# One batch of context products instead of two, three loads spread over three steps, a transposition one step later

## The chip, the cores and the metric

The kernel runs on one core of a Trainium2 chip. A core has a tensor engine (PE in the profile, its weight loads apart as PEld), a vector engine (DVE), a scalar engine (ACT), GpSimd (POOL) and a queue engine for transfers (SP). They run side by side and wait for one another on semaphores. Transfers are issued by SP, ACT or POOL. The metric is the device time of one execution, 2389.86 us before the change (median of three runs, 2388.6 to 2394.87).

## The reference

One layer of a diffusion trunk for 128 context tokens and 1024 latent tokens of width 1024. Three parts matter here.

```python
h = rmsnorm(x, norm1) * (1.0 + sc1) + sh1        # sh, sc, g: six rows of SiLU(cond) @ w_ada + b_ada
...                                               # branch A (conv) gives ya, branch B (recurrence) gives yb
mix = jnp.dot(jax.nn.sigmoid(ga) * ya + jax.nn.sigmoid(gb) * yb, w_o)
x = x + g1 * mix
h2 = rmsnorm(x, norm2) * (1.0 + sc2) + sh2
# expert choice: each of 16 experts takes its best 128 latent and its best 16 context tokens
top_w, top_idx = lax.top_k(jnp.swapaxes(aff, 1, 2), cap)
xs = h2[bidx, top_idx]
hid = jax.nn.silu(xs @ w_g[e]) * (xs @ w_u[e])
ys = (hid @ w_d[e]) * top_w
x = x + g2 * scatter_add(ys)                      # then the final rmsnorm
```

## The kernel before

The program runs in stages. Two of them are touched.

**The merge stage** (about 1209 to 1442 us) multiplies the two branches by their output matrices. `merge_tensor` takes 48 steps, p = 0 for branch A and p = 1 for branch B, each a 128-row block of weights by a chunk of 384 tokens. Between the steps, at the numbers in `MOD_STEPS` (the first are 4, 7, 10, 12, 14, 16, 18, 21), PE also makes the modulation rows b (`mod_rows`, L772), from a slice `AM` of `w_ada` of 1 MB. There is one `AM` buffer: SP loads slice b (`mod_weights`, L662) when the rows of b - 1 are made (`am_mm`). SP's program is one list (`merge_sync`): weight blocks (`wload`, L222), the slices AM, and at b == 8 the three chunks of branch B's operand (`OBL_FULL`, L733, 1.5 MB each). The operand is first used in p = 1.

**The expert stage** (about 1599 us to the end) goes through the experts' three matrices in the order gate 0, up 0, gate 1, down 0, up 1, gate 2, down 1, up 2 and so on. Each matrix comes in four chunks of 1 MB, numbered q; a chunk's turn is a slot. `WF` has eight chunk buffers, so chunk q goes into the buffer of q - 8; SP loads it (L590) when that chunk's context products are through (`ctx_used`) and its low half is made (`l_made`). ACT rounds each chunk to `WH` (`high`, L2441), DVE makes the rest `WL` (`low`, L2540), both three slots ahead, into rings of five.

On PE a slot is twelve matmuls of 128 by 512 for the latent rows: eight with WH (L2383), four with WL (L2389). After the fourth slot of a matrix come that matrix's context products (L2404): 32 f32 matmuls with 16 columns of weights each, four side by side in the array, straight from the four chunks in `WF`. A record count of 64 in the profile is 32 of them. Results of gate, up and down for the context stand in PS[6], PS[7] and PS[7], up and down in halves of one bank.

Around the slots of expert e:

- `numbers(e)` on DVE reads the token numbers that PE counted (`places`, L2327 and L2329), from the one-hot tile OH (`one_hot`, L2518), and writes the row indices IDX.
- `fetch(e)` on POOL gathers the rows with two indirect transfers: XG (latent, L2287) and XC (context, L2289). `rows_t(e)` on PE transposes them (L2339, L2343); ACT and DVE split them (`rows_high`, `rows_low`).
- `sigmoid` on ACT and `silu` on DVE make SiLU of the gate; `rows_t(e + 1)` waits for `silu(e)` or an earlier one, as its banks hold the gate until then.
- `hidden` multiplies gate and up, `hidden_t` on PE transposes the product (L2351).
- `results(e)` on DVE weighs the down product (YC, YS) and stands in DVE's order at the first up slot of e + 1; `add_rows(e)` on POOL adds them into x1 (L2297, L2299). After the last of these SP loads x1 for the final norm (L2272).

A gate's first slot waits until `numbers` of the next expert has made its indices:

```python
if e:
    pe.wait_ge(xl_made, 3 * e + 3)
    pe.wait_ge(idx_made, 2 * min(e + 1, LAST) + 2)
```

Of the kernel before, what the change touches and what calls it, by code (L numbers as in the profile page):

```python
# [9 lines left out]
AX = mybir.AxisListType  # L10
# [18 lines left out]
NE = 16  # L29
CAP_L = 2 * TL * P // NE  # L30
CAP_C = 2 * P // NE
# [11 lines left out]
C_IOTA = C_MK + 2 * P  # L43
# [42 lines left out]
def trunk(nc, x_prompt, x_sample, state, cond, c_ctx, w_ada, b_ada, norm1, w_in, conv_w, conv_b,  # L86
# [3 lines left out]
    with ctx:  # L90
# [22 lines left out]
        ob_d = scratch("ob_d", [D, T])  # L113
# [12 lines left out]
        CST = keep("CST", [P, C_END])  # L126
# [573 lines left out]
        def merge_sync(sp):  # L700
# [18 lines left out]
                for b in range(4, NB):  # L719
                    if b < 8:  # L720
                        sp.wait_ge(m_product, b + 5)
                        if b == 6:
                            sp.wait_ge(am_mm, 3)
                            mod_weights(sp, 3)
                    else:
                        if b == 8:
                            sp.wait_ge(am_mm, 4)
                            mod_weights(sp, 4)
                            sp.wait_ge(y0_kept, 2)
                            sp.wait_ge(m_product, 4)  # L730
                            for n in range(NCH):
                                cols = slice(n * CH, (n + 1) * CH)
                                sp.dma_start(OBL_FULL[:, :, cols],  # L733
                                             ob_d.rearrange("(k p) t -> p k t", p=P)[:, :, cols]) \
                                  .then_inc(ch_in[NCH + n], 16)
# [927 lines left out]
        POST = mx("POST", [P, TN, NE + 1])  # L1663
# [574 lines left out]
        def at(kind, e, kp):  # L2238

            return ORDER_W.index((kind, e, kp))  # L2240
# [9 lines left out]
        def done(eng, kind, e):  # L2250

            eng.wait_ge(used, at(kind, e, 3) + 1)
            eng.wait_ge(ctx_used, at(kind, e, 3) + 1)

        with nc.Block() as block:
# [25 lines left out]
            def _(pool):  # L2281
                def fetch(e):

                    pool.wait_ge(idx_made, 2 * e + 2)
                    if e:
                        pool.wait_ge(x_t, 3 * e)
                    pool.indirect_dma_start(XG[:], None, h2_d, bass.IndirectOffsetOnAxis(IDX[:, 0, e:e + 1], 0)) \  # L2287
                        .then_inc(xg_in, 16)
                    pool.indirect_dma_start(XC[:], None, h2_quarters,  # L2289
                                            bass.IndirectOffsetOnAxis(IDX[:, 2, e:e + 1], 0)) \  # L2290
                        .then_inc(xg_in, 16)
# [30 lines left out]
            def _(pe):  # L2322
# [23 lines left out]
                def hidden_t(e):  # L2346
# [8 lines left out]
                        ins = nc.tensor.transpose(PS[7][:, c * P:(c + 1) * P], SGC[:, c * P:(c + 1) * P], IDENT)  # L2355
                    ins.then_inc(hid_t, 1)

                def slot(q):
                    kind, e, kp = ORDER_W[q]
                    bank = {"g": 0, "u": 2, "d": 4}[kind]  # L2360
                    ctx_out = {"g": PS[6][:, 0:GW], "u": PS[7][:, 0:GW], "d": PS[7][:, GW:2 * GW]}[kind]
# [29 lines left out]
                    ins.then_inc(used, 1)  # L2391
                    if q == 3:
                        pe.wait_ge(idx_made, 4)
                    ctx_at = 1 if (kind, e) == ("u", LAST) else 3
                    if kp == ctx_at:
                        if kind == "u" and e:
                            pe.wait_ge(ys_made, 3 * e - 2)
                        if ctx_at < 3:
                            pe.wait_ge(h_made, q - kp + 4)
                        for c in range(4):  # L2400
                            for k in (2 * c, 2 * c + 1):
                                lhs = (HC if kind == "d" else XCT[:, e % 2])[:, k % 2, 32 * c:32 * c + CAP_C]
                                for j in range(4):
                                    ins = nc.tensor.matmul(ctx_out[32 * j:32 * j + CAP_C, :], lhs,  # L2404
                                                           WF[:, (q - kp + c) % 8, k % 2, GW * j:GW * j + GW],
                                                           start=(k == 0), stop=(k == KT - 1))
                            ins.then_inc(ctx_used, 1)
# [104 lines left out]
            def _(dve):  # L2512
                def one_hot(e):
                    if e:
                        dve.wait_ge(place, e)
                    for t in range(TN):
                        iota = CST[:, C_IOTA:C_IOTA + P] if t < TL else CX[:, 0:P]
                        ins = nc.vector.tensor_scalar(OH[:, t], iota, POST[:, t, e:e + 1], None, ALU.is_equal)  # L2518
                    ins.then_inc(oh_made, 1)

                def numbers(e):
                    dve.wait_ge(place, e + 1)
                    for i, c in ((0, 384), (1, 392)):
                        nc.vector.tensor_reduce(TW[:, i, e:e + 1], PS[6][:, c + 2:c + 5], AX.X, ALU.add)
                        ins = nc.vector.tensor_scalar(IDX[:, i, e:e + 1], PS[6][:, c:c + 1], PS[6][:, c + 1:c + 2],
                                                      None, ALU.add)
                    ins.then_inc(idx_made, 1)
                    if e == LAST:
                        nc.vector.tensor_scalar(TOKF[:], PS[6][:, 392:393], PS[6][:, 393:394], None, ALU.add)
                    nc.vector.tensor_scalar(TOK4[:], PS[6][:, 392:393], PS[6][:, 393:394], 4.0,  # L2530
                                            ALU.add, ALU.mult).then_inc(tok4, 1)
                    dve.wait_ge(tok4, e + 1)
                    nc.vector.tensor_tensor(IDX[:, 2, e:e + 1], TOK4[:], CX[:, P:P + 1], ALU.add).then_inc(idx_made, 1)

# [142 lines left out]
```

## Time and profile before

| | value |
|---|---|
| runs | 2389.86 us (2388.6 to 2394.87) |
| profiled execution, its own time | 2389.91 us |
| its span, first to last instruction | 2387.9 us |
| PE busy | 2275.7 us, 95% |
| DVE busy | 1403.2 us, 59% |
| ACT busy | 1140.9 us, 48% |
| POOL busy | 466.2 us, 20% |
| mean transfer rate | 158 GB/s over the span |

A timeline row gives start, length, engine, line, operation, out <- in, tile, count, and in brackets the idle time ahead of it with what ended it. A merged row starts with its first instruction. A row of the view by stretches gives the busy time and, in brackets, the count of each engine, then the granted PE clock as a share of 2.4 GHz, the busy share of the transfer engines and their rate.

### The profile page before, as it was taken

What the parts mean: (1) busy time and instruction counts of PE and PEld (TensorE: products, weight loads), DVE (VectorE), ACT (ScalarE), POOL (GpSimd) and SP (SyncE); (2) the same over time, 40 slices, a digit from 0 to 9 for tenths busy, and PEclk for the clock granted to TensorE, in tenths of its full rate; (3) what the DMA queues carried; (4) which work ended last, traced back from release to release, by engine and by line L of the source; (5) the groups of instructions that cost most, each with busy time, mean ns of one, the idle gap of its engine ahead of it and who ended that gap; (6) DMA issues with size and microseconds to landing.
All of it is one profiled execution on the core that took longest, in us unless ns stands there. A gap on an engine that the chain in (4) does not pass through costs nothing. (4 is left out here: it accounts for less than half of the span.)

```text
span 2387.9 us, 46012 instructions
## 1 busy us (share of the span) xinstructions
PE 2275.7 (95%) x18050; PEld 2024.2 (85%) x18050; DVE 1403.2 (59%) x2762; ACT 1140.9 (48%) x1860; POOL 466.2 (20%) x600
## 2 busy tenths in 40 slices
PE   5899999999999999999999998949999999999996
PEld 4899999999999999999998997836777777777774
DVE  4563545636455463545642424487887787788766
ACT  5545445444554545445431203325555665666564
POOL 0110112102021210112110112422232232223212
PEclk8999999999999999999999999969999999999997
DMA  7112121120212112121257644445888888888877
GB/s 270 30 49 77 33 81 38 58 67 29 88 38 67 52 47 74 33 81 38 87 181 251 219 128 145 155 163 223 293 292 298 296 309 304 295 295 292 304 293 266
DMA packets 230795, 378.38 MB, mean 158 GB/s; under 512 B 12391, under 2 KB 162231, under 8 KB 230622
## 3 DMA queue, kind: packets, MB, share of 16 engines
q1 hardware_dynamic: 215812, 330.77, 38.7%
q0 software_dynamic: 14640, 44.97, 7.0%
q8 instruction: 143, 2.34, 0.4%
q14 instruction: 30, 0.25, 0.0%
q10 hardware_dynamic: 170, 0.05, 0.0%
HBM read 331.28 MB, written 44.60 MB: 157 GB/s over the span
## 5 line engine op out<-in xcount | busy, mean ns | idle before, releaser
L1034 PE MATMUL bank<-HT,W 128*128 128x384 f32 x5760 | 1042.4, 338 | 12.0 <-ACT HT L312 7.7
L1034 PEld LDWEIGHTS bank<-HT,W 128*128 128x128 f32 x5760 | 997.2, 188 | 14.7 <-issue 8.2
L2540 DVE TENSOR_TENSOR WL<-WF,WH 128x2048 fp32r<-128x2048 f32 x192 | 433.8, 2287 | 152.5 <-ACT WH L2441 152.4
L2441 ACT ACTIVATE WH<-WF 128x2048 fp32r<-128x2048 f32 x192 | 358.0, 1916 | 205.1 <-DMA WF<-in_w_e_down_dram 129.3
L2297 POOL DMA_INDIRECT x_d<-YS,IDX x15 | 86.3, 5752 | 504.2 <-DVE YS L2578 504.2
L2383 PE MATMUL bank<-WH,XH 128*128 128x512 f32 x512 | 167.9, 409 | 0.0
L2383 PE MATMUL bank<-WH,XL 128*128 128x512 f32 x512 | 159.6, 393 | 0.0
L804 PE MATMUL bank<-YO,W 128*128 128x384 f32 x864 | 158.8, 339 | 0.4 <-DVE YO L862 0.3
L804 PEld LDWEIGHTS bank<-YO,W 128*128 128x128 f32 x864 | 150.9, 190 | 3.1 <-DVE YO L862 0.7
L1615 POOL TENSOR_TENSOR KH<-X 128x256 f32<-128x256 f32 x32 | 26.5, 837 | 575.3 <-DVE X L1382 404.8
L2389 PE MATMUL bank<-WL,XH 128*128 128x512 f32 x512 | 137.0, 389 | 0.0
L1367 DVE TENSOR_TENSOR W<-W_FULL,W 128x1024 fp32r<-128x1024 f32 x80 | 98.1, 1227 | 34.4 <-ACT W L1174 34.4
L2404 PE MATMUL bank<-WF,XCT 128*16 128x256 f32 x2048 | 116.7, 380 | 0.0
L2383 PEld LDWEIGHTS bank<-WH,XL 128*128 128x128 f32 x512 | 97.3, 190 | 21.6
L2383 PEld LDWEIGHTS bank<-WH,XH 128*128 128x128 f32 x512 | 91.3, 190 | 28.3 <-issue 13.6
L2389 PEld LDWEIGHTS bank<-WL,XH 128*128 128x128 f32 x512 | 96.2, 188 | 20.1
L2404 PEld LDWEIGHTS bank<-WF,XCT 128*16 128x16 f32 x2048 | 56.6, 97 | 55.6 <-issue 11.3
L1374 DVE TENSOR_SCALAR KK<-ZS,CWP 128x384 f32<-128x384 f32 x48 | 23.0, 479 | 136.7 <-ACT ZS L1189 136.6
L1482 DVE TENSOR_SCALAR ON<-bank,RST 128x128 f32<-128x128 f32 x72 | 25.2, 350 | 117.9 <-ACT RST L1301 117.8
L1270 ACT ACTIVATE QR<-bank 128x384 f32<-128x384 f32 x48 | 23.6, 491 | 131.8 <-PE bank L1034 131.8
L1174 ACT ACTIVATE W<-W_FULL 128x1024 fp32r<-128x1024 f32 x80 | 83.7, 1047 | 0.0
L2383 PE MATMUL bank<-WH,HH 128*128 128x512 f32 x256 | 82.1, 402 | 1.5 <-ACT HC L2459 1.5
(309 smaller groups left out, 3339.1 us busy)
## 6 DMA issues: line engine op xcount, KB each, us to landing
WF<-in_w_e_gate_dram SPq DMA_DIRECT2D x64, 1024.0 KB, 8.1
WF<-in_w_e_up_dram SPq DMA_DIRECT2D x64, 1024.0 KB, 8.0
WF<-in_w_e_down_dram SPq DMA_DIRECT2D x64, 1024.0 KB, 9.9
W_FULL<-in_w_in_dram SPq DMA_DIRECT2D x80, 512.0 KB, 3.8
AM<-in_w_ada_dram SPq DMA_DIRECT2D x16, 1024.0 KB, 5.8
sg_d<-QR SPq DMA_DIRECT2D x48, 192.0 KB, 1.9
GL<-sg_d POOLq DMA_DIRECT2D x48, 192.0 KB, 3.9
AW<-in_w_ada_dram SPq DMA_DIRECT2D x4, 2048.0 KB, 17.7
```

Source lines behind the costliest of these rows:

```text
L804: ins = nc.tensor.matmul(PS[j % 4][:, 0:CH], W[:, m, a, k, :], rhs, start=(i == 0 and k == 0), stop=(i == 2 and k == KT - 1))
L1034: ins = nc.tensor.matmul(bank[:, 0:CH], W[:, slot, a, k, :], HT[:, b, k, at * CH:(at + 1) * CH], start=(i == 0 and k == 0), stop=(i == 2 a ...
L1174: nc.scalar.activation(W[:, slot, 0], W_FULL[:, slot, 1], ACT.Copy).then_inc(w_hi, 1)
L1367: nc.vector.tensor_tensor(W[:, slot, 1], W_FULL[:, slot, 1], W[:, slot, 0].bitcast(F32), ALU.subtract).then_inc(w_lo, 1)
L1482: nc.vector.tensor_scalar(ON[:, t % 2], PS[2 + t % 2][:, 0:P], RST[:], None, ALU.mult) \
L1615: nc.gpsimd.tensor_tensor(KH[:, k % 2, 0], xs[:, :, P:XW].to_broadcast([P, 2, P]), xs[:, :, 1:XW], ALU.subtract).then_inc(kh_diff, 1)
L2297: pool.indirect_dma_start(x1_d, bass.IndirectOffsetOnAxis(IDX[:, 0, e:e + 1], 0), YS[:], None, compute_op=ALU.add).then_inc(y_out, 16)
L2383: nc.tensor.matmul(PS[bank + h][:], part[:, k, :], WH[:, q % NR_, kk, 512 * h:512 * h + 512], start=(k == 0 and part is hi_), stop=False)
L2389: ins = nc.tensor.matmul(PS[bank + h][:], hi_[:, k, :], WL[:, q % NR_, kk, 512 * h:512 * h + 512], start=False, stop=(k == KT - 1))
L2404: ins = nc.tensor.matmul(ctx_out[32 * j:32 * j + CAP_C, :], lhs, WF[:, (q - kp + c) % 8, k % 2, GW * j:GW * j + GW], start=(k == 0), stop= ...
L2441: nc.scalar.activation(WH[:, q % NR_], WF[:, q % 8], ACT.Copy).then_inc(h_made, 1)
L2540: nc.vector.tensor_tensor(WL[:, q % NR_], WF[:, q % 8], WH[:, q % NR_].bitcast(F32), ALU.subtract).then_inc(l_made, 1)
```

## The change

1. SP issues the first chunk of `OBL_FULL` at b = 8, the second at b = 9, the third at b = 10, each ahead of that step's AM slice.
2. The context products move into a function `context`. Those of up e + 1 come straight after those of down e, ahead of the four up slots, and wait there until all four up chunks have landed. The wait of PE for `ys_made` ahead of them goes; `results(e)` instead waits until they are through. In the last expert they stood after the second up slot.
3. For e = 0, `rows_t(1)` comes after the third up slot instead of the second, and `places(2)` after the fourth (behind the context products) instead of the third.
4. `numbers` writes the index of the latent rows first and signals it; `fetch` starts the XG gather on that signal and waits for the second only ahead of XC. An index that nothing reads is no longer written.
5. `one_hot` compares all eight latent tiles in one tensor_tensor of 128 by 1024 with two operands in SBUF, in place of eight tensor_scalar of 128 by 128.

```diff
-                            for n in range(NCH):
-                                cols = slice(n * CH, (n + 1) * CH)
-                                sp.dma_start(OBL_FULL[:, :, cols], ...).then_inc(ch_in[NCH + n], 16)
+                        if b < 8 + NCH:
+                            n = b - 8
+                            cols = slice(n * CH, (n + 1) * CH)
+                            sp.dma_start(OBL_FULL[:, :, cols], ...).then_inc(ch_in[NCH + n], 16)
                         sp.wait_ge(am_mm, b - 3)
                         mod_weights(sp, b - 3)
...
-                    pool.wait_ge(idx_made, 2 * e + 2)
+                    pool.wait_ge(idx_made, 2 * e + 1)
...
+                    pool.wait_ge(idx_made, 2 * e + 2)
                     pool.indirect_dma_start(XC[:], None, h2_quarters, ...)
...
+                def context(kind, e, first):
+                    ctx_out = {"g": PS[6][:, 0:GW], "u": PS[7][:, 0:GW], "d": PS[7][:, GW:2 * GW]}[kind]
+                    for c in range(4):
+                        if kind == "u" and e:
+                            pe.wait_ge(we_in[(first + c) % 8], 16 * ((first + c) // 8 + 1))
+                        for k in (2 * c, 2 * c + 1):
+                            ...
+                        ins.then_inc(ctx_used, 1)
...
-                    ctx_at = 1 if (kind, e) == ("u", LAST) else 3
-                    if kp == ctx_at:
-                        if kind == "u" and e:
-                            pe.wait_ge(ys_made, 3 * e - 2)
-                        ...
+                    if kp == 3 and (kind != "u" or e == 0):
+                        context(kind, e, q - 3)
+                    if kp == 3 and kind == "d" and e < LAST:
+                        context("u", e + 1, q + 1)
...
-                    if kp == 1 and kind == "u" and e < LAST:
+                    if kp == (1 if e else 2) and kind == "u" and e < LAST:
                         rows_t(e + 1)
-                    if kp == 2 and kind == "u" and e + 2 < NE:
+                    if kp == (2 if e else 3) and kind == "u" and e + 2 < NE:
...
-                    for t in range(TN):
-                        iota = CST[:, C_IOTA:C_IOTA + P] if t < TL else CX[:, 0:P]
-                        ins = nc.vector.tensor_scalar(OH[:, t], iota, POST[:, t, e:e + 1], None, ALU.is_equal)
+                    nc.vector.tensor_tensor(OH[:, 0:TL], CST[...].unsqueeze(1).to_broadcast([P, TL, P]),
+                                            POST[:, 0:TL, e:e + 1].to_broadcast([P, TL, P]), ALU.is_equal)
...
                 def results(e):
                     done(dve, "d", e)
+                    dve.wait_ge(ctx_used, at("u", e + 1, 3) + 1)
```

SP's list in the merge stage, from the AM slice 4 on, before (AM is the slice of w_ada, OBL_FULL branch B's operand, W_FULL a weight block):

```order
L662 DMA AM<-in_w_ada_dram 128x8x256
L733 DMA OBL_FULL<-ob_d 128x8x384 x3
L662 DMA AM<-in_w_ada_dram 128x8x256
L222 DMA W_FULL<-in_w_out_b_dram 128x8x128
L662 DMA AM<-in_w_ada_dram 128x8x256
L222 DMA W_FULL<-in_w_out_b_dram 128x8x128
```

and the same place now:

```order
L662 DMA AM<-in_w_ada_dram 128x8x256
L734 DMA OBL_FULL<-ob_d 128x8x384
L662 DMA AM<-in_w_ada_dram 128x8x256
L222 DMA W_FULL<-in_w_out_b_dram 128x8x128
L734 DMA OBL_FULL<-ob_d 128x8x384
L662 DMA AM<-in_w_ada_dram 128x8x256
L222 DMA W_FULL<-in_w_out_b_dram 128x8x128
L734 DMA OBL_FULL<-ob_d 128x8x384
```

One chunk instead of three stands between the AM slices 4 and 5; the other two stand ahead of slices 6 and 7.

PE's list at the end of down 0 and the start of up 1, before (HC and XCT are the context rows of down and of gate and up, XH and HH the rounded latent rows):

```order
L2389 MATMUL bank<-WL,HH 128x512 x4
L2404 MATMUL bank<-WF,HC 16x256 x32
L2383 MATMUL bank<-WH,XH 128x512 x2
L2383 MATMUL bank<-WH,XL_14485 128x512 x2
L2383 MATMUL bank<-WH,XH 128x512 x2
```

and now:

```order
L2404 MATMUL bank<-WL,HH 128x512 x4
L2369 MATMUL bank<-WF,HC 16x256 x32
L2369 MATMUL bank<-WF,XCT 16x256 x32
L2398 MATMUL bank<-WH,XH 128x512 x2
L2398 MATMUL bank<-WH,XL_14485 128x512 x2
```

The 32 products with XCT came from behind the fourth up slot, where the next gate's first slot now follows the up slots directly.

DVE's list at the start of the expert stage, before (OH is the one-hot tile, TW the weights, TOK and IDX the row numbers, bank the counts of `places`):

```order
L2518 TENSOR_SCALAR OH<-CST,POST 128x128 x8
L2518 TENSOR_SCALAR OH<-CX,POST 128x128
L2524 TENSOR_REDUCE TW<-bank 128x1
L2525 TENSOR_SCALAR IDX<-bank 128x1
L2524 TENSOR_REDUCE TW<-bank 128x1
L2525 TENSOR_SCALAR IDX<-bank 128x1
L2530 TENSOR_SCALAR TOK_14481<-bank 128x1
L2533 TENSOR_TENSOR IDX<-TOK_14481,CX 128x1
L2518 TENSOR_SCALAR OH<-CST,POST 128x128 x8
L2518 TENSOR_SCALAR OH<-CX,POST 128x128
L2540 TENSOR_TENSOR WL<-WF,WH 128x2048
```

and now:

```order
L2521 TENSOR_TENSOR OH<-CST,POST 128x1024
L2523 TENSOR_SCALAR OH<-CX,POST 128x128
L2528 TENSOR_SCALAR IDX<-bank 128x1
L2532 TENSOR_SCALAR TOK_14481<-bank 128x1
L2535 TENSOR_REDUCE TW<-bank 128x1 x2
L2537 TENSOR_TENSOR IDX<-TOK_14481,CX 128x1
L2521 TENSOR_TENSOR OH<-CST,POST 128x1024
L2523 TENSOR_SCALAR OH<-CX,POST 128x128
L2544 TENSOR_TENSOR WL<-WF,WH 128x2048
```

The latent index is the first operation instead of the second behind `places`, and the signal that starts POOL comes with it instead of with the last.

## Rows read from the trace of the kernel before

**Rows 1.** The profile's page, the chain that ended last, by line.

```profile
PE bank L2383 14%; PE bank L2389 6%; PE bank L2404 6%; DMA x_d<-YC,IDX 1%; POOL x_d L2297 1%; PE bank L2339 1%; PE bank L2351 1%; DMA out_dram<-XF 0%; DMA XF<-x_d 0%; ACT SG L2503 0%; PE bank L2343 0%; DMA XC<-h_d,IDX 0%; PE bank L2327 0%; PE bank L2355 0%; DVE OH L2518 0%
```

**Rows 2.** Busy time by engine in the stretch 1688 to 2331 us.

```profile
1688.00:2331.00 643.00, 643.00 (x5052) 472.67 (x5048) 499.95 (x543) 390.68 (x332) 162.43 (x53) 1.00 0.83 297
```

**Rows 3.** Timeline of PE in the merge stage.

```profile
1278.01 1.07 PE L772 MATMUL bank<-AM,CT 128*2 128x64 f32 x64
1279.02 8.60 PE L804 MATMUL bank<-YO,W 128*128 128x384 f32 x48
1292.99 1.89 PE L772 MATMUL bank<-AM,CT 128*2 128x64 f32 x64 [5.38 <-DMA AM<-in_w_ada_dram]
1294.81 10.31 PE L804 MATMUL bank<-YO,W 128*128 128x384 f32 x48
```

**Rows 4.** Timeline of SP's queue in the merge stage.

```profile
1270.08 6.78 SPq L733 DMA_DIRECT2D OBL_FULL<-ob_d  x3
1279.15 2.27 SPq L662 DMA_DIRECT2D AM<-in_w_ada_dram  x1
```

**Rows 5.** Line 662 from 1290 to 1300 us: the next AM slice's landing.

```profile
DMA to landing us min/median/max: 6.0/6.0/6.0
```

**Rows 6.** Timeline of DVE at the start of the expert stage.

```profile
1598.75 1.66 DVE L2518 TENSOR_SCALAR OH<-CST,POST 128x128 bf16<-128x128 f32 x8 [1.07 <-PEq L105]
...
1601.10 0.16 DVE L2524 TENSOR_REDUCE TW<-bank 128x1 f32<-128x3 f32 x1 [0.50 <-PE bank L2329]
...
1603.68 2.28 DVE L2540 TENSOR_TENSOR WL<-WF,WH 128x2048 fp32r<-128x2048 f32 x1
...
1617.60 8.89 DVE L2540 TENSOR_TENSOR WL<-WF,WH 128x2048 fp32r<-128x2048 f32 x4
```

**Rows 7.** Timeline of POOL at the start of the expert stage.

```profile
1602.19 1.01 POOL L2287 DMA_INDIRECT XG<-h_d,IDX  x1 [11.96 <-DVE IDX L2533]
1603.51 0.98 POOL L2289 DMA_INDIRECT XC<-h_d,IDX  x1 [0.30 <-issue]
...
1617.44 9.89 POOL L2289 DMA_INDIRECT XC<-h_d,IDX  x1 [0.30 <-issue]
```

**Rows 8.** Timeline of PE at the start of the expert stage.

```profile
1607.16 1.94 PE L2339 MATMUL bank<-CST,XG 128*128 128x128 f32 x8 [6.11 <-DMA XC<-h_d,IDX]
...
1635.62 1.16 PE L2339 MATMUL bank<-CST,XG 128*128 128x128 f32 x8 [4.13 <-DVE SGC L2568]
...
1647.83 0.73 PE L2383 MATMUL bank<-WH,XH 128*128 128x512 f32 x2
```

**Rows 9.** Timeline of PE, end of an up matrix and two gate slots.

```profile
1969.73 1.07 PE L2389 MATMUL bank<-WL,XH 128*128 128x512 f32 x4
1970.73 3.65 PE L2404 MATMUL bank<-WF,XCT 128*16 128x256 f32 x64
1974.31 0.73 PE L2383 MATMUL bank<-WH,XH 128*128 128x512 f32 x2
...
1977.16 0.62 PE L2383 MATMUL bank<-WH,XH 128*128 128x512 f32 x2
...
1979.88 1.03 PE L2351 MATMUL bank<-CST,SG 128*128 128x128 f32 x8
```

**Rows 10.** Timeline of DVE, the last index of the expert after next.

```profile
1970.18 0.16 DVE L2533 TENSOR_TENSOR IDX<-TOK,CX 128x1 uint32<-128x1 f32 x1
```

**Rows 11.** Line 590: the up chunks issued from 2313.9 to 2316.5 us.

```profile
DMA to landing us min/median/max: 4.9/7.3/9.8
```

**Rows 12.** Timeline of all engines at the last down matrix but one.

```profile
2327.49 3.65 PE L2404 MATMUL bank<-WF,HC 128*16 128x256 f32 x64
...
2332.61 0.48 DVE L2574 SCALAR_TENSOR_TENSOR YC<-bank,TW,G2C 128x256 f32<-128x256 f32 x1
...
2334.32 8.89 DVE L2540 TENSOR_TENSOR WL<-WF,WH 128x2048 fp32r<-128x2048 f32 x4
...
2334.68 9.97 POOL L2297 DMA_INDIRECT x_d<-YS,IDX  x1 [34.50 <-DVE YS L2578]
```

More of the change, by code:

```diff
@@ L730, in merge_sync @@
                             sp.wait_ge(m_product, 4)
-                            for n in range(NCH):
-                                cols = slice(n * CH, (n + 1) * CH)
-                                sp.dma_start(OBL_FULL[:, :, cols],
-                                             ob_d.rearrange("(k p) t -> p k t", p=P)[:, :, cols]) \
-                                  .then_inc(ch_in[NCH + n], 16)
+                        if b < 8 + NCH:
+                            n = b - 8
+                            cols = slice(n * CH, (n + 1) * CH)
+                            sp.dma_start(OBL_FULL[:, :, cols],
+                                         ob_d.rearrange("(k p) t -> p k t", p=P)[:, :, cols]) \
+                              .then_inc(ch_in[NCH + n], 16)
                         sp.wait_ge(am_mm, b - 3)
@@ L2356, in hidden_t @@
                     ins.then_inc(hid_t, 1)
+                def context(kind, e, first):
[4 more added lines that the diff above has]
+                        for k in (2 * c, 2 * c + 1):
+                            lhs = (HC if kind == "d" else XCT[:, e % 2])[:, k % 2, 32 * c:32 * c + CAP_C]
+                            for j in range(4):
+                                ins = nc.tensor.matmul(ctx_out[32 * j:32 * j + CAP_C, :], lhs,
+                                                       WF[:, (first + c) % 8, k % 2, GW * j:GW * j + GW],
+                                                       start=(k == 0), stop=(k == KT - 1))
+                        ins.then_inc(ctx_used, 1)
                 def slot(q):
@@ L2360, in slot @@
                     bank = {"g": 0, "u": 2, "d": 4}[kind]
-                    ctx_out = {"g": PS[6][:, 0:GW], "u": PS[7][:, 0:GW], "d": PS[7][:, GW:2 * GW]}[kind]
                     hi_, lo_ = (HH, HL) if kind == "d" else (XH[:, e % 2], XL2[:, e % 2])
@@ L2393, in slot @@
                         pe.wait_ge(idx_made, 4)
-                    ctx_at = 1 if (kind, e) == ("u", LAST) else 3
-                    if kp == ctx_at:
-                        if kind == "u" and e:
-                            pe.wait_ge(ys_made, 3 * e - 2)
[L2398 to L2407, printed above, removed]
+                    if kp == 3 and (kind != "u" or e == 0):
+                        context(kind, e, q - 3)
+                    if kp == 3 and kind == "d" and e < LAST:
+                        context("u", e + 1, q + 1)
                     if kp == 1 and kind == "g" and e:
                         hidden_t(e - 1)
-                    if kp == 1 and kind == "u" and e < LAST:
+                    if kp == (1 if e else 2) and kind == "u" and e < LAST:
                         rows_t(e + 1)
-                    if kp == 2 and kind == "u" and e + 2 < NE:
+                    if kp == (2 if e else 3) and kind == "u" and e + 2 < NE:
                         pe.wait_ge(xl_made, 3 * e + 6)
@@ L2515, in one_hot @@
                         dve.wait_ge(place, e)
-                    for t in range(TN):
-                        iota = CST[:, C_IOTA:C_IOTA + P] if t < TL else CX[:, 0:P]
-                        ins = nc.vector.tensor_scalar(OH[:, t], iota, POST[:, t, e:e + 1], None, ALU.is_equal)
-                    ins.then_inc(oh_made, 1)
+                    nc.vector.tensor_tensor(OH[:, 0:TL], CST[:, C_IOTA:C_IOTA + P].unsqueeze(1).to_broadcast([P, TL, P]),
+                                            POST[:, 0:TL, e:e + 1].to_broadcast([P, TL, P]), ALU.is_equal)
+                    nc.vector.tensor_scalar(OH[:, CTX], CX[:, 0:P], POST[:, CTX, e:e + 1], None, ALU.is_equal) \
+                      .then_inc(oh_made, 1)
                 def numbers(e):
                     dve.wait_ge(place, e + 1)
[L2523 to L2527, printed above, removed]
+                    nc.vector.tensor_scalar(IDX[:, 0, e:e + 1], PS[6][:, 384:385], PS[6][:, 385:386], None, ALU.add) \
+                      .then_inc(idx_made, 1)
                     if e == LAST:
@@ L2531, in numbers @@
                                             ALU.add, ALU.mult).then_inc(tok4, 1)
+                    for i, c in ((0, 384), (1, 392)):
+                        nc.vector.tensor_reduce(TW[:, i, e:e + 1], PS[6][:, c + 2:c + 5], AX.X, ALU.add)
                     dve.wait_ge(tok4, e + 1)
```

## The prediction

> **What bounds the kernel now.** I read the table by engine first: PE is busy 95% of the span, so time is to be won where PE stands idle or where its list gets shorter. The chain that ended last is PE's three expert lines, and behind them the transfers of the last rows [rows 1]. In the view by stretches the reader is to see that from 1688 to 2331 us PE is busy in every microsecond at a granted clock of 1.00, its upper level of 2.4 GHz, while the transfer engines are at 0.83 and DVE works 500 of 643 us [rows 2]. There only a shorter list helps, and any new wait costs in full, once per expert. Then I read PE's idle times from 1200 us on, in the list of waits and in the timeline. Three of them are touched: 5.38 us for a slice of w_ada [rows 3], 6.11 us for the first gathered rows and 4.13 us for SiLU [rows 8]. Last came the timelines of the engines that PE waits for.
>
> The sum is made against the profiled execution, 2389.91 us (span 2387.9 and 2.0 around it). That is 0.05 us from the median of the runs.
>
> **Merge stage: -7.9 us.** SP issues the three operand chunks and then slice 5 [rows 4]; the 5.8 MB were through at 1292.99, when PE could start the rows it waited for [rows 3], so some 0.25 MB per us. PE lost 5.38 us waiting. The rows behind took 1.89 in place of 1.07 and the next two steps 10.31 in place of 8.60 [rows 3], as on the lower level of 1.2 GHz. Sum 5.38 + 0.82 + 1.71 = 7.9. With one chunk ahead, slice 5 is still issued at 1279.15, since it waits for the rows of slice 4. A slice that finds the queue empty lands in 6.0 [rows 5], so at 1285.2. PE wants it after 1279.02 + 8.60 = 1287.6: 2.4 us early. The second chunk now stands in front of slice 6. Issued behind a weight block at about 1281.5, block and chunk (2.1 MB) are through by 1290 at 0.25 MB per us. Slice 6 is issued at 1288.6 and lands by 1296 at the latest; PE wants it two steps later, at 1297.1. The third chunk has three steps of 4.2 us until slice 7 is wanted. Nothing uses the operand before p = 1, so its own delay is hidden. Bounds: the whole 7.9, or half of it if a neighbouring slice becomes the late one.
>
> **First gather: +1.2 us.** The one-hot tile of eight 128-wide operations takes 1.66 [rows 6]. One tensor_tensor of 128 by 1024 is taken at half of a 128 by 2048 one, 2.28 [rows 6], so 1.2 with its start: 0.43 less, and `places` comes that much earlier. The index is now the first operation behind it (about 0.2) and POOL starts some 0.3 after the signal, the gap between its two issues [rows 7]. XG then starts 0.5 after `places` instead of 1.09 (1602.19 against 1601.10). That looks like a gain of 1.0. But POOL's transfers get held up by DVE. XC started 0.17 us ahead of a WL subtraction and took 0.98; another time it started 0.16 ahead of four of them, from 1617.60 to 1626.49, and took 9.89, until 0.84 after the last [rows 6, 7]. So an indirect issue that comes together with, or after, such an operation waits for its end. Now the list between `places` and the first WL subtraction is shorter: small operations 0.5, one-hot 1.2, the ninth tile 0.25, so it starts at +1.9 instead of +2.58. XC starts at +1.8 if XG goes through at once, at +2.9 if the new one-hot holds XG up. Either way it has no lead of 0.17 and ends at 1.9 + 2.28 + 0.84 = +5.0, against 1604.49 - 1601.10 = 3.4. Net 5.0 - 3.4 - 0.43 = +1.2. Bounds: -1.0 if XC slips through, +2.5 if XG as well waits for the WL subtraction. I take +1.2, which holds whether or not the one-hot stops XG.
>
> **SiLU wait in the first expert: -3.7 us.** PE waited from 1631.49 to 1635.62 [rows 8]. Now the third up slot, 2.72, runs there, until 1634.2. Its chunk was rounded and its rest made long before. `silu(0)` hangs on the gate's context products and ACT, so the transposes still start at 1635.62: the wait shrinks to 1.4. Then come transposes 1.0, fourth slot 2.85, context 3.67 and `places` 0.25. Now there is a new wait: the gate's first slot needs the indices of `numbers(2)`, which can only follow `places(2)` directly ahead. The small operations take 0.6 and the signal 0.1: 0.7 us. The gate starts at 1644.1, against 1647.83 [rows 8]. Of the 3.7, 2.1 is wait. The other 1.6 is pace: from 1635.62 to 1647.83 PE needed 12.2 us for two slots, transposes, `places` and a batch, which at the pace of rows 9 take 10.6, so for a while it ran on the lower clock; I expect that not to come after a wait of 1.4. Bounds: -2.1 if it comes all the same, -4.4 if the index wait is hidden.
>
> **Context batches: -4.2 us.** The batch of 64 records takes 3.58 (1970.73 to 1974.31). The four matmuls ahead of it take 1.00 where four of an ordinary slot's twelve (2.72 / 12 = 0.227 each) take 0.91, and the slot behind it takes 2.85 where an ordinary one takes 2.72 [rows 9]. One batch behind the other saves 0.09 + 0.13 = 0.22, and up to 0.16 more as the array need not fill again; I take 0.3. It happens 15 times, of which 14 lie ahead of the point where the tail decides: -4.2. Bounds: -5.6, and 0 if the four landing waits between the products eat it up; nothing in the trace shows such a batch.
>
> What could turn this into a loss are the waits. The up chunks must all have landed when the down batch ends. The last four were issued until 2316.5 and landed within 9.8, so by 2326.3; the down batch ended at 2327.49 + 3.58 = 2331.1 [rows 11, 12]. That leaves 4.7 us. The down chunks come earlier now, as their buffers come free before the up slots, so they are no longer in the way. The next gate's first slot follows 3.8 us closer behind `places`: it would start at 1974.31 - 3.80 = 1970.5 [rows 9]. The index was complete at 1970.18 + 0.16 = 1970.34 [rows 10], and the shorter `numbers` brings it 0.24 forward: 0.4 to spare.
>
> **Tail: +2.0 us.** `results(14)` ran at 2332.61, when DVE was through with its WL work, 1.5 after the down batch [rows 12]. Now it waits for the up batch, 2331.1 + 3.45 + 0.1 = 2334.6. The four WL subtractions behind it move along, and POOL's scatter, which took 9.97 because they shut it out [rows 12], ends as much later. The scatter, the reading back of x1 and the last stores are the end of the chain [rows 1], so +2.0 stays. PE's own list ends 0.4 earlier and does not matter there. Bounds 0 and +2.5.
>
> Sum: -7.9 + 1.2 - 3.7 - 4.2 + 2.0 = -12.6, so 2377.3 us.
>
> **Rivals.**
> 1. XC slips through, because a DVE subtraction does not hold POOL up as I read it: -1.0 in place of +1.2, 2375.1. For it: one XC out of two did slip through [rows 7]. Against: its lead of 0.17 is gone. This is also what the skill's second statement would give. Chance 0.12.
> 2. The batch does not save what it says: the array pauses at each landing wait, 0 in place of -4.2, 2381.5. For it: no such batch in the trace. Against: 0.22 of the 0.3 are in rows 9. Chance 0.14.
> 3. Another slice is late in the merge stage, as chunks two and three now stand in front of slices 6 and 7: half of 7.9 lost, 2381.2. For it: slice 6 has 1 us to spare at the slow rate. Against: that rate was that of a full queue. Chance 0.10.
> 4. Slower: the index wait. If DVE comes to `numbers` one WL subtraction later than now (2.2 us), the gate's first slot waits 2.2 - 0.4 = 1.8 us in each of 14 experts, +25, so 2402. It decides from 0.4 + 12.6 / 14 = 1.3 us of delay on. For it: DVE has no gap in the up matrix. Against: `results` now starts nearer to the first up slot, which gives DVE 1.4 us. Chance 0.06.
>
> **How the numbers follow.** The forecast has 0.58, and 2377.3 is its time. What a measurement of this kernel can tell from no change is about 0.3%, 7.2 us, so faster means under 2382.7. That takes nearly all of the forecast and of rival 1, 0.10 of rival 2 and 0.07 of rival 3: 0.86. The rest of rivals 2 and 3 and a little of the forecast make 0.09 for no change; rival 4 gives 0.05 slower, 0.01 of it being a shorter delay. The range of 2371.5 to 2384 takes in the low ends of the batch and the gather, and rivals 1 to 3; rival 4 stays outside.
>
> **What would show it.** Right: no idle time of PE ahead of L772 at 1287 us; two batches of 64 records with 7.0 us from the first to the next slot; a wait of 1.4 us ahead of the first expert's second transposes and 0.7 ahead of the next gate; XC of the first gather at some 2 us or more in POOL's timeline; YC of the last `results` 3.5 us after its down batch. Wrong: an idle time of PE ahead of a gate's first slot in every expert, or PE waiting for up chunks between the two batches.

## The result, and the profile after

The changed kernel took 2371.56 us, the median of four runs (2368.46 to 2372.39), beside 2390.14 us for the kernel before. The ratio is 0.9917, 95% interval 0.9899 to 0.9934: about 19 us faster, where 12.6 had been forecast. The profiled execution took 2370.88 us with a span of 2368.9, 19.0 us under that of before, and the account below is made between these two.

**Merge.** PE's timeline, with start, length, line and tile. It answers to [rows 3].

```profile
1278.53 1.07 PE L773 MATMUL bank<-AM,CT 128*2 128x64 f32 x64
1279.53 8.60 PE L805 MATMUL bank<-YO,W 128*128 128x384 f32 x48
1288.06 1.07 PE L773 MATMUL bank<-AM,CT 128*2 128x64 f32 x64
1289.07 8.60 PE L805 MATMUL bank<-YO,W 128*128 128x384 f32 x48
1297.59 1.07 PE L773 MATMUL bank<-AM,CT 128*2 128x64 f32 x64
```

The modulation rows at 1288.06 follow without a wait; the 5.38 us are gone, and so are the 1.89 and the 10.31 of the lower clock level. The last of these rows stood here in the kernel before:

```profile
1305.05 1.07 PE L772 MATMUL bank<-AM,CT 128*2 128x64 f32 x64
```

It comes 7.46 us earlier, although the first row shown began 0.52 us late (1278.53 against 1278.01), for reasons further ahead: 8.0 us were won here.

**First gather.** DVE, POOL and PE in the timeline; it answers to [rows 6, 7, 8].

```profile
1592.44 0.22 DVE L2528 TENSOR_SCALAR IDX<-bank 128x1 uint32<-128x1 f32 x1 [0.50 <-PE bank L2331]
...
1592.91 1.22 DVE L2521 TENSOR_TENSOR OH<-CST,POST 128x1024 bf16<-128x1024 f32 x1
1592.95 2.07 POOL L2288 DMA_INDIRECT XG<-h_d,IDX  x1 [10.92 <-DVE IDX L2528]
...
1594.24 2.28 DVE L2544 TENSOR_TENSOR WL<-WF,WH 128x2048 fp32r<-128x2048 f32 x1
1595.32 2.06 POOL L2291 DMA_INDIRECT XC<-h_d,IDX  x1 [0.30 <-issue]
...
1599.42 1.94 PE L2341 MATMUL bank<-CST,XG 128*128 128x128 f32 x8 [7.01 <-DMA XC<-h_d,IDX]
```

The new one-hot holds XG up (2.07 instead of 1.01) and the subtraction holds XC up (2.06 instead of 0.98). PE then waits 7.01 us instead of 6.11, but `places` came 0.43 earlier. From the end of XC's issue to PE's start it takes 2.04 us (1597.38 to 1599.42), where it took 2.67 (1604.49 to 1607.16).

**SiLU and the gate behind it.** PE's timeline; it answers to [rows 8].

```profile
1627.24 1.06 PE L2341 MATMUL bank<-CST,XG 128*128 128x128 f32 x8 [1.41 <-DVE SGC L2572]
...
1636.04 0.70 PE L2398 MATMUL bank<-WH,XH 128*128 128x512 f32 x2 [0.85 <-DVE IDX L2537]
```

The wait of 4.13 is 1.41, and the new wait for indices is 0.85.

**Context batches.** PE's timeline at one of the 14 places; it answers to [rows 9].

```profile
1940.65 3.65 PE L2369 MATMUL bank<-WF,HC 128*16 128x256 f32 x64
1944.11 3.64 PE L2369 MATMUL bank<-WF,XCT 128*16 128x256 f32 x64
1947.68 0.73 PE L2398 MATMUL bank<-WH,XH 128*128 128x512 f32 x2
```

From the first batch to the next slot it takes 7.03 us; no wait stands between the batches.

**Tail.** DVE and POOL behind the last down matrix but one; it answers to [rows 12].

```profile
2310.67 3.65 PE L2369 MATMUL bank<-WF,HC 128*16 128x256 f32 x64
...
2318.01 0.48 DVE L2579 SCALAR_TENSOR_TENSOR YC<-bank,TW,G2C 128x256 f32<-128x256 f32 x1 [2.13 <-PE bank L2369]
2318.41 1.40 DVE L2583 SCALAR_TENSOR_TENSOR YS<-bank,TW,G 128x512 f32<-128x512 f32 x2
2319.72 8.89 DVE L2544 TENSOR_TENSOR WL<-WF,WH 128x2048 fp32r<-128x2048 f32 x4
2320.08 3.37 POOL L2299 DMA_INDIRECT x_d<-YS,IDX  x1 [40.37 <-DVE YS L2583]
...
2323.75 1.88 POOL L2301 DMA_INDIRECT x_d<-YC,IDX  x1 [0.30 <-issue]
```

Here is the surprise. `results(14)` is late as forecast, 7.34 us behind the start of the down batch instead of 5.12. But the scatter of YS, begun 0.36 us into the same four subtractions as before, takes 3.37 us instead of 9.97. The grouped view of POOL says the same of all experts (busy us, mean ns):

```profile
L2299 POOL DMA_INDIRECT x_d<-YS,IDX x15 | 51.1, 3403 | 516.0 <-DVE YS L2583 516.0
L2301 POOL DMA_INDIRECT x_d<-YC,IDX x15 | 28.0, 1865 | 4.6 <-issue 4.6
```

Before, the mean was 5752 ns: 13 of 15 scatters took 5.60 or 5.61, one 3.41, the last 9.97. The chain that ended last shows what hangs on it (start, length, work):

```profile
2320.08 3.37 POOL x_d L2299
...
2323.75 6.04 DMA x_d<-YC,IDX
...
2333.43 13.06 DMA XF<-x_d
...
2349.48 8.23 DMA out_dram<-XF
...
2358.49 1.59 POOL out_dram L2319
```

The final rows are read back from 2329.81 on (SP's list ahead of the transfer XF), 19.14 us behind the start of the down batch; before it was 22.30.

### The profile page after: what moved, and what is told of

It reads as the page before. It is cut to its first block and busy times, and to the rows that moved or that the text cites. A ratio compares the mean times of both kernels' runs of the same rounds, so it can differ in the third digit from the quotient of the medians.

```text
span 2368.9 us, 45897 instructions
## 1 busy us (share of the span) xinstructions
PE 2263.0 (96%) x18050; PEld 2021.3 (85%) x18050; DVE 1393.6 (59%) x2634; ACT 1139.0 (48%) x1860; POOL 391.1 (17%) x600
## 5 line engine op out<-in xcount | busy, mean ns | idle before, releaser
L2299 POOL DMA_INDIRECT x_d<-YS,IDX x15 | 51.1, 3403 | 516.0 <-DVE YS L2583 516.0
L2369 PEld LDWEIGHTS bank<-WF,XCT 128*16 128x16 f32 x2048 | 58.2, 97 | 53.2 <-issue 6.0
```

Source lines behind the costliest of these rows:

```text
L2299: pool.indirect_dma_start(x1_d, bass.IndirectOffsetOnAxis(IDX[:, 0, e:e + 1], 0), YS[:], None, compute_op=ALU.add).then_inc(y_out, 16)
```

## The experiments

Times are medians of runs on one chip beside the kernel before on that chip; spans and rows are of one profiled execution each. "Tail" is the time from the start of the last-but-one down context batch to the end: 60.46 us before, 58.24 after. One execution's tail is good to about 1 us: with the last part as it was before, three more traces below give 60.2 to 61.2, and with the last part of the changed kernel three more give 57.2 to 57.5.

**The four parts, each alone on the kernel before.** The edits are pieces of the diff, so they are named, not shown. First the merge loads:

> The kernel before with one part alone: the second merge operand loaded one chunk per step. Theory (the stall at the six modulation steps is gone whole and nothing follows it): span 2387.9 - 7.9 = 2380.0 us, two vector rows of 8.60 us with 1.07 us between them in the merge, everything behind it shifted by 7.4 to 7.9 us, the last part unchanged: 60.4 us from the last-but-one expert's down context products to the end, its scatter of rows held 9.97 us. Rival (a clock gain belongs to this part): behind the merge, the low-clock spell at the start of the expert stage is 6.8 us long instead of 10.2 and the shift grows to 8.2 us, as in the changed kernel: 2379.2 us.

Measured: 2382.77 beside 2389.46 us, ratio 0.9972 (0.9962 to 0.9983); span 2380.5, tail 60.17, last scatter 9.97. The theory's figure came out. The spell of 6.83 us on the lower clock came with it, but the next two runs, which leave the merge alone, show the same spell, and a second execution of the changed kernel shows 10.24.

Next `context()` and the wait in `results`:

> The kernel before with one part alone: down and up context products in one batch, results wait for it. Theory T1 (the batch puts the vector results 2.2 us later while ScalarE's high parts stay where they are, so the next weight subtraction has its operand ready before GpSimd's scatter starts, and the scatter gets in after one subtraction): 14 x 0.356 = 5.0 us in the experts and 2.2 us in the last part, span 2387.9 - 7.2 = 2380.7 us; the row scatter takes 3.4 us at all 15 experts. Rival T2 (the short scatter comes from another part, the order of the index numbers or the one-hot as one operation): scatter 5.6 us at the experts and 9.97 us at the last, last part 62.4 us as forecast, span 2387.9 - 5.0 + 2.0 = 2384.9 us.

Measured: 2381.95, ratio 0.9966 (0.9954 to 0.9979); span 2379.8, tail 57.24. POOL's timeline at the last scatters:

```profile
2331.93 3.36 POOL L2297 DMA_INDIRECT x_d<-YS,IDX  x1 [40.37 <-DVE YS L2582]
2335.60 1.88 POOL L2299 DMA_INDIRECT x_d<-YC,IDX  x1 [0.31 <-issue]
```

All 15 scatters took 3.36 to 3.41. The batch, with the results' wait for it, lets POOL through without the other parts; T2 is out. From down batch 0 to down batch 14 this run takes 648.78 us where the kernel before takes 652.73: 3.95 us won, not the 5.0 of the theory.

Next the transposes of the second expert's rows, one step later:

> The kernel before with one part alone: the first expert's step that transposes the second expert's rows, and the placement products behind it, one step later. Theory: the 5 us stall of TensorE behind SiLU shrinks to 1.4 us: span 2387.9 - 3.4 = 2384.5 us. Rival (the wait moves to the next step, where the numbers of the third expert come late by as much): within 1 us of 2387.9.

Measured: 2385.82, ratio 0.9983 (0.9974 to 0.9993), 3.6 us off the median; span 2382.7. PE's wait there is 1.41 us, and the new wait for indices 1.11. The span fell by more than the median; of its 5.3 us, 2.05 lie ahead of the edited place (`places` at 1598.61 for 1600.66), where this execution spent 6.8 us less on the lower clock level.

Last the index order and the one-hot:

> The kernel before with one part alone: row numbers first, the first gather issued on them, the one-hot rows in one operation. Theory T1: the first gather is held by the one-hot operation, 0.5 us later than before net (2388.4 us); in the experts the context gather takes 1.0 us instead of 2.46 and nothing on TensorE's path changes; the row scatters stay at 5.6 us and 9.97 us. Rival T2 (this part is what lets the scatter through): scatters of 3.4 us, the last part 4 us shorter, span about 2384.4 us.

Measured: 2389.8, ratio 1.0 (0.999 to 1.0009); span 2390.6, first XG and XC 2.07 and 2.05 us, last scatter 9.97. This part is worth nothing by itself. The four medians add up to -6.7 - 7.5 - 3.6 + 0.3 = -17.5, about 1 us short of the 18 to 19 of the whole. The rows show where a part of that kind can be: with the old index order the 14 batches won 3.95 us and the wait for indices was 1.11, in the whole change 4.98 and 0.85. In the experts behind the first two the last index is complete 0.26 to 0.43 us ahead of the gate's first slot in the run with the batch alone, and 0.45 to 0.62 ahead in the whole. So the new order seems to pay only beside the other two parts; no run tried that pair apart.

**Why the scatter got through: first theory (T1, the ready operand).** In the changed kernel the second subtraction's high part was ready 0.7 to 1.6 us before the scatter began; in the kernel before, wherever the scatter was held up, it became ready 0.4 to 1.5 us after. Two runs attack that from both sides. On the changed kernel, in `high(q)`:

```
+ if (kind, kp) == ("g", 0) and e >= 2:    act.wait_ge(ys_made, 3 * e - 3)
+ if (kind, e, kp) == ("d", LAST, 0):      act.wait_ge(ys_made, 3 * LAST)
```

> The changed kernel, with one wait more on ScalarE: from the second expert's results on, the high part of the weight rows that the second subtraction behind them reads is made only after VectorE's results are done (it was done 1.5 us before the scatter began; now it ends some 1.7 us after, still before the first subtraction's end). VectorE's idle time ahead of the results stays. Theory T1 (GpSimd gets in between two subtractions only if the second one's operand was ready before the scatter began): the row scatter goes from 3.4 back to 5.6 us in the experts and to 5.6 to 10 us at the last, the last part grows by 2.2 to 6 us, span 2371 to 2375 us. Rival T3 (VectorE's idle time ahead of the results, or the moment at which the scatter begins, decides): scatters of 3.4 us as in the changed kernel, span 2368.9 us within 1 us.

Measured: 2370.35, span 2368.7. At the last results, ACT's high parts (three in one row, the first 1.92 us long) and POOL's scatter:

```profile
2320.59 5.53 ACT L2451 ACTIVATE WH<-WF 128x2048 fp32r<-128x2048 f32 x3 [7.31 <-DVE YS L2588]
2320.75 3.37 POOL L2299 DMA_INDIRECT x_d<-YS,IDX  x1 [40.37 <-DVE YS L2588]
```

The high part now ended 1.76 us after the scatter's start, and all 15 scatters still took 3.37 to 3.41. On the kernel before, in `add_rows(e)`:

```
  pool.wait_ge(ys_made, 3 * e + 3)
+ pool.wait_ge(h_made, at("u", e + 1, 3) + 2)
```

> The kernel before, with one wait more on GpSimd: the scatter of the rows starts only when ScalarE has made the high part that the second weight subtraction behind the results reads (0.7 us later than it started, in most experts). Context products stay apart. Theory T1: the scatter now gets in after the first subtraction: 2.7 us instead of 5.6 us in the experts, about 2.7 instead of 9.97 us at the last, so the loads of the final rows start some 5 to 6 us earlier and the span falls by 4 to 6 us, to 2382 to 2384 us. Rival T3: it waits for the same subtractions as before, 4.9 us in the experts and 9.3 us at the last, span within 1 us of 2387.9.

Measured: 2388.45, ratio 0.9997 (0.9988 to 1.0007), and at the last scatter:

```profile
2338.45 8.27 POOL L2298 DMA_INDIRECT x_d<-YS,IDX  x1 [36.21 <-ACT WH L2442]
2347.02 1.55 POOL L2300 DMA_INDIRECT x_d<-YC,IDX  x1 [0.30 <-issue]
```

The operand was ready 0.73 us ahead of the scatter, which still waited for all four subtractions. The ready operand is out on both sides.

**Second theory (T3): DVE's idle time.** What is left beside it in the tail's rows is the 2.13 us in which DVE stands idle ahead of the results. Before, DVE had run for 12.4 us without a gap when the scatter was asked for at 2334.68:

```profile
2322.27 2.29 DVE L2540 TENSOR_TENSOR WL<-WF,WH 128x2048 fp32r<-128x2048 f32 x1 [7.71 <-ACT WH L2441]
...
2326.01 6.69 DVE L2540 TENSOR_TENSOR WL<-WF,WH 128x2048 fp32r<-128x2048 f32 x3
```

So one run adds the gap to the kernel before, at every other expert, without the batch:

```
  def results(e):
      done(dve, "d", e)
+     if e % 2 == 0:
+         dve.wait_ge(used, at("u", e + 1, 1) + 1)
```

> The kernel before, context products apart as they were, with one wait more on VectorE: at every other expert (the last-but-one's results among them) the results wait for TensorE's second up step, so VectorE stands idle some 2 us ahead of them, as it does in the changed kernel. Theory T3 (VectorE's idle time ahead of the results decides whether GpSimd gets in between the two subtractions behind them): scatters of 3.4 us at these 8 experts, of 5.6 us at the 7 others; at the last 3.4 us instead of 9.97, 2.1 us later begun: last part 2 to 4 us shorter, span 2384 to 2386 us. Rival T4 (something else in the batch decides, the order of TensorE's work or ScalarE's): 5.6 us at all, 9.97 us at the last, last part 2 us longer, span about 2390 us.

and the other fills it in the changed kernel, at the same experts (FILL is new and nothing reads it; the results' wait for the batch now stands behind it):

```
+     if e % 2 == 0:
+         for h in range(2):
+             nc.vector.tensor_reduce(FILL[:, e, h:h + 1], G2[:], AX.X, ALU.add)
      dve.wait_ge(ctx_used, at("u", e + 1, 3) + 1)
```

> The changed kernel with VectorE's idle time ahead of the results filled at every other expert (the last-but-one's results among them): two sums over a row of 1024, 2.2 us together, whose outputs nothing reads. The batch stays. Theory T3: at these 8 experts GpSimd waits for both subtractions, 5.6 us (9.97 us at the last), at the 7 others 3.4 us; last part 4 us longer, span about 2373 us. Rival T4: 3.4 us at all, span 2369 us.

With the gap added, DVE and then POOL at the last results, and an expert without the gap:

```profile
2376.84 0.48 DVE L2576 SCALAR_TENSOR_TENSOR YC<-bank,TW,G2C 128x256 f32<-128x256 f32 x1 [4.31 <-PE bank L2389]
...
2378.56 8.88 DVE L2540 TENSOR_TENSOR WL<-WF,WH 128x2048 fp32r<-128x2048 f32 x4
```

```profile
2328.51 5.61 POOL L2297 DMA_INDIRECT x_d<-YS,IDX  x1 [35.23 <-DVE YS L2580]
...
2378.92 3.37 POOL L2297 DMA_INDIRECT x_d<-YS,IDX  x1 [38.90 <-DVE YS L2580]
```

The scatters run 3.40, 5.61, 3.40, 5.61 and so on: 8 short ones where the gap is, 7 long ones where it is not. The gap came out at 4.3 us, not the 2 that I had in mind. The tail is 58.50, 2.0 us under that of before. The time as a whole was missed by 45 us: 2430.02, span 2425.8. The later results made PE wait, 29.0 us at `places` alone (seven waits for DVE's XCT copy), which my sum had left out.

With the gap filled, the same views:

```profile
2316.86 2.33 DVE L2581 TENSOR_REDUCE FILL<-G 128x1 f32<-128x1024 f32 x2
2319.12 0.47 DVE L2583 SCALAR_TENSOR_TENSOR YC<-bank,TW,G2C 128x256 f32<-128x256 f32 x1
...
2320.82 8.88 DVE L2545 TENSOR_TENSOR WL<-WF,WH 128x2048 fp32r<-128x2048 f32 x4
```

```profile
2275.14 3.41 POOL L2300 DMA_INDIRECT x_d<-YS,IDX  x1 [33.52 <-DVE YS L2587]
...
2321.18 9.97 POOL L2300 DMA_INDIRECT x_d<-YS,IDX  x1 [40.47 <-DVE YS L2587]
```

Again 8 to 7, the other way round: 5.6 where the gap is filled, 3.4 where it is not, 9.97 at the last. The results themselves came no later (7.38 us behind the down batch, against 7.34). The tail is 63.82, and the time 2377.91 (2375.1 to 2378.9), 6.5 us over the 2371.46 of the changed kernel on the same chip. T3 holds on both sides, and T4, that something else in the batch decides, is out.

**A better version.** The one-hot of the second expert goes back to nine operations with a scalar:

> The changed kernel, with the one-hot rows of the second expert again as nine operations with a scalar (all other experts in one operation). Theory: the first gather was held by that one operation (2.07 us) and its context part by the first weight subtraction (2.06 us); both now take 1.0 us, TensorE's wait before the first transposes falls from 7.0 to about 5.5 us: span 2368.9 - 1.5 = 2367.4 us. Rival (the second gather is held by the subtraction in turn, or the later subtraction makes the first slot late by as much): span within 0.5 us of 2368.9 or above.

Measured: 2369.77, span 2366.7; XG 1.01 and XC 0.97 us, PE's wait 5.64 instead of 7.01. Not all of that reaches the second transposes, since the clock rose later behind the restart (5.8 us, against 4.05): from `places` to there it takes 34.7 us, against 35.2 to 35.9 in five traces with the one operation. And another order at the last expert:

```
+ if (kind, e, kp) == ("u", LAST, 0):
+     low(q + LEAD)                 # ahead of results(e - 1); no longer behind them
...
+ dve.wait_ge(h_made, q + (2 if ORDER_W[q] == ("d", LAST, 0) else 1))
```

> The changed kernel with another order on VectorE at the last expert alone: the weight subtraction that follows the last-but-one results goes ahead of them, into VectorE's 2.1 us of idle time, and the next one waits for one more high part. No subtraction then stands beside the scatter of the rows. Theory: scatter 1.0 to 1.5 us instead of 3.4, context scatter 1.0 instead of 1.9, loads of the final rows 2.6 to 3.1 us earlier, and the last expert's products, at most 0.8 us later, still end ahead of their use: span 2368.9 - 2.8 = 2366.1 us. Rival (the end hangs on the last expert's products or on the bandwidth of the loads): no gain, 2368.9 us or up to 0.8 us more.

Measured: 2371.06, span 2369.5, tail 57.37. That is 0.9 us under the 58.24 of the changed kernel's first trace, but inside the 57.2 to 58.2 of the four traces with its last part: nothing was won that can be told from the spread, where 2.8 had been forecast. POOL was through, but the rows were not:

```profile
2321.59 1.57 POOL L2299 DMA_INDIRECT x_d<-YS,IDX  x1 [40.36 <-DVE YS L2583]
2323.47 1.55 POOL L2301 DMA_INDIRECT x_d<-YC,IDX  x1 [0.30 <-issue]
2331.95 1.00 POOL L2314 DMA_INDIRECT XG<-x_d,IDX  x1 [6.93 <-DMA x_d<-YC,IDX]
```

From the start of the YC scatter to its landing it took 8.22 us, where the changed kernel needs 6.04: the wait moved from POOL to the transfer, and the read-back began no earlier (19.53 us behind the down batch). What the transfer waited for was not tried. The traces show a candidate: the last of the four weight chunks that SP issues behind the down batch lands 14.8 us behind that batch's start in the changed kernel and 15.6 here, and the rows of YS 2.9 and 2.8 us after it. Both edits, and the changed kernel beside them:

> The changed kernel with both edits tried on it: the second expert's one-hot rows as nine operations with a scalar, and the other order on VectorE at the last expert. Theory: the parts add, 1.5 us at the first gather and 0.9 us at the end: span 2366.5 us, 2.4 us under the changed kernel on the same chip. Rival (the first gather's gain is a matter of the clock's phase): within 1 us of the changed kernel.

> The changed kernel once more, on the same chip as the run with both edits: span 2368.9 us within 1 us, time about 2371 us.

Measured: 2369.74 (2369.02 to 2371.0), ratio to before 0.9917 (0.9904 to 0.9931), against 2371.46 (2370.21 to 2372.47), ratio 0.9923 (0.9909 to 0.9936). The version with both edits has the lower median by 1.7 us, but the two sets of runs overlap: that it beats the changed kernel is likely, not shown. What it has won lies at the first gather (34.7 us from `places` to the second transposes again); its tail is 57.71, so the second edit adds nothing.

## Why the prediction was wrong, point by point

- **Merge, -7.9 forecast.** Right: -8.0 in the rows, and -8.0 in the rows again when it stood alone (its whole span fell by 7.5).
- **First gather, +1.2 forecast.** Right in mechanism, too high: +0.5 with the one-hot's gain. XG was held by the one-hot and XC by one subtraction, and XC's issue ended 4.94 us behind `places` where I had 5.0. But I counted to the end of the issue, and PE waits for the landing: it came 2.04 us behind the end of the held issue, where it had come 2.67 behind the free one's. I had left that stretch out, as if it could not change.
- **SiLU, -3.7 forecast.** Right: -3.4; the waits were 1.41 and 0.85 for 1.4 and 0.7, and no lower clock followed. (From the rows I used, the split is 2.0 of wait and 1.7 of pace, not 2.1 and 1.6.)
- **Context batches, 14 x 0.3 forecast.** Mis-sized: from the 0th to the 14th down batch the shift grows from 11.84 to 16.82, so 4.98 or 0.356 each. The upper end I had named, 0.22 + 0.16 = 0.38, was nearer than the middle I chose. No row showed the 0.16; what the rows show in its place is 0.12, as the second batch starts 3.46 us behind the first (1940.65 to 1944.11) and one alone took 3.58. The 0.4 us to spare for the index was the thin place I took it for, as the run with the batch alone shows.
- **Tail, +2.0 forecast. This step failed; it came out as -2.2.** I wrote that the subtractions "move along, and POOL's scatter, which took 9.97 because they shut it out, ends as much later". The first half was right, 2.2 us. The second took a duration from the trace as if it belonged to the pair of operations, when it belonged to the state in which DVE came to them. My change put a wait into DVE's list, and after that idle time the scatter waits for one subtraction and not for four. It ends 6.6 us sooner after its start, and the YC scatter takes 0.3 more. So the account is -6.6 for the scatter, +2.2 for the later results, +0.3 for YC and +0.9 for a longer landing (4.2 instead of 3.3 us from the end of YC's issue to the read-back): the read-back comes 3.2 us earlier, and the end 2.2 in this pair of traces (by the other tails above, nearer 3). Of the 6.4 us between the forecast and the profile, 4.2 are this term. Filling the idle time brought the 9.97 back, and with it a time of 2377.9. That this is within 1 us of my forecast is partly luck: its tail is 3.4 us over that of before where I had 2.0, and the other terms won about 1 more than I had.
- **The clock, not in the sum.** About 1.4 us. The kernel before ran 10.24 us on the lower level at the start of a stage near 1442, this one 6.83. The view by stretches at its end (span of the stretch, length, busy time of PE, PEld, DVE, ACT and POOL, granted clock, transfer share, GB/s):

```profile
1437.00:1443.00 6.00, 2.99 (x7) 2.44 (x8) 4.90 (x3) 6.00 (x4) 0.07 (x1) 0.50 0.87 291
1443.00:1449.00 6.00, 6.00 (x27) 4.92 (x27) 6.00 (x4) 1.43 (x2) 0.00 (x0) 1.00 1.08 375
```

and in the kernel before, where PE had started again at 1447.49 instead of 1440.01:

```profile
1443.00:1449.00 6.00, 1.51 (x4) 1.26 (x5) 4.25 (x4) 6.00 (x4) 1.54 (x5) 0.50 0.68 237
1449.00:1455.00 6.00, 6.00 (x22) 4.78 (x20) 6.00 (x4) 2.89 (x3) 0.00 (x0) 0.74 1.07 355
```

PE worked 4.6 us on the lower level there and works 3.0 now, which gives 0.8 us. Behind the first gather the clock rose 4.05 us after PE's restart instead of 5.4, another 0.6. The parts run alone show such spells of either length, so I do not count them as the change's.

The sum of what was measured, with the late start as +0.5: -8.0 + 0.5 - 0.8 + 0.5 - 0.6 - 3.4 - 5.0 - 2.2 = -19.0.

Every sign that I had named for "right" appeared, from the idle time gone at 1287 us to the late YC. None of them looked at the scatter, so they could not catch the step that failed.

The rivals: 1 is out, since DVE's two-operand work did hold both gathers; 2 and 3 are out by the batch and merge rows (the one wait for a slice that is left, 0.51 us at 1340.69, was 0.55 at 1348.17 before); 4 did not come, as PE was busy in all of 1680 to 2308 us.

The Trainium skill, page "SBUF — State Buffer", section "Who interferes with whom", calls the ports that DVE shares with GpSimd an exclusive lock and says, of DVE's two-port modes, that whoever issues first has them for the whole instruction. The changed kernel's scatters look like a lock of one instruction (3.4 us, ending 1.4 to 1.5 after the first subtraction). The kernel before does not agree: its last scatter was kept out over three boundaries between subtractions. A hold of one instruction instead of the 9.97 of the trace would have given the tail's term the right sign, but the trace that I had spoke against it.

## What to carry to other kernels

A hold-up read from a trace belongs to the state of the engine that causes it, not to the pair of instructions; when a change puts idle time ahead of that engine's work, price the hold-up at one instruction as well as at all of them. A wait can earn more on another engine than it costs on its own: here the results' wait put them 2.2 us later and let the scatter through 6.6 us sooner. And where a blocked engine is freed, look at once for what the transfer behind it waits for; of 6.6 us freed, 3.2 reached the read-back. Last, the worth of a part alone is not its worth beside the others: the new index order gave nothing alone.

## What the runs showed of the hardware

- GpSimd's indirect scatter, asked for 0.36 us after a 128x2048 fp32 subtraction with both operands in SBUF had started, was kept out over all back-to-back subtractions (two, 5.6 us; four, 9.97) when DVE had run without a gap for 12.4 us (14.7 in the run with the filled gap), and let in after the first (3.4 us) when DVE had stood idle 1.9 to 2.1 us (4.3 in the run with the added gap) ahead of the three operations before it. Start times and spacing of the subtractions were the same to 0.02 us. Why idle time that far back matters, how short it may be, and whether it is the idle time as such or the number of operations since it, stays open.
- In kernels of the first kind six scatters in four traces did get in after one subtraction without such idle time; in each of them the second subtraction began 0.04 to 0.35 us after the first's end, where otherwise it begins 0.08 before it.
- A change of the operand's readiness (ScalarE's part done 1.5 us before or 1.76 after the scatter's start) made no difference.
- A one-hot of 128x1024 as one tensor_tensor took 1.22 us instead of 1.66 for eight operations, and held an indirect gather to 2.07 us from 1.01.
- A held gather loses less than its issue shows: from the end of XC's issue to PE's start it took 1.85 to 2.04 us in the six traces where the first one's issue was held (2.05 or 2.06), and 2.67 to 2.86 in the eight where it was not (0.97 to 1.04).
